# A decoder layer's expert mixer: normed and residual rows of tiles 2 and 3 kept in SBUF and copied by ScalarE

### Which function is being tuned?

```python
    x = x + (gate_ssd * y_ssd + gate_gla * y_gla) @ w_out
    hn = rmsnorm(x, norm2_w).reshape(b * l, D_MODEL)
    x = x + peer(hn, peer_w_q, peer_sub_keys, peer_u, peer_v).reshape(b, l, D_MODEL)
    ...
        best, pos = lax.top_k(cand, PEER_TOPK)
        idx = jnp.take_along_axis(cidx, pos, axis=-1)
        gate = jax.nn.softmax(best, axis=-1).astype(xb.dtype)
        hid = jax.nn.gelu(jnp.einsum('thkd,td->thk', expert_u[idx], xb), approximate=False)
        return jnp.einsum('thk,thkd->td', gate * hid, expert_v[idx])
```

### Which lines change?

For rounds 2 and 3 (`held`) the normed and residual rows are neither stored nor loaded. Sixteen ScalarE copies of 32 x 1024 (`hx`) write the four quarter layouts from the tile that the norm wrote; they are handed out two per pair of slots, eight from pair 3 of the previous round's last head on, and eight from its pair 7 on. The closing addition (`fadd`) reads the residual rows where they lie. Rounds 0, 1 and the samples are as before.

```diff
@@ second_half: strands of the second half
-               step([("hrt", 1, c)], 0, ("hn", 1, c), ("keep", 1, c)),
+               step([("hrt", 1, c)], 0, ("hn", 1, c), *([("keep", 1, c)] if c == 2 else [])),
@@
+def held(r):
+
+    return ROUNDS[r][0] == "t" and ROUNDS[r][1] >= 2
@@ peer_order
+    moves = []
...
-            if r + 1 < len(ROUNDS):
+            if r + 1 < len(ROUNDS) and not held(r + 1):
                 order.append(("xl", r + 1))
...
             order.append(("gelu", u, g))
             order.append(("diag", u, g))
-            if u == last_pair[r] and r + 1 < len(ROUNDS):
-                if g == 3:
-                    order.append(("hnl", r + 1, 0))
-                if g == 7 and ROUNDS[r + 1][0] == "t":
-                    order.append(("hnl", r + 1, 1))
+            if u == last_pair[r] and r + 1 < len(ROUNDS) and g in (3, 7):
+                half = g // 4
+                if held(r + 1):
+                    moves.extend(("hx", r + 1, 2 * half + i, k4) for i in range(2) for k4 in range(P // QUART))
+                elif not half or ROUNDS[r + 1][0] == "t":
+                    order.append(("hnl", r + 1, half))
+            if moves:
+                order.append(moves.pop(0))
...
             order.append(("front", u, g, 1))
+            if moves:
+                order.append(moves.pop(0))
             finish_pair(u, g)
@@ ScalarE
+                elif kind == "hx":
+                    r, tg, k4 = at
+                    act.wait_ge(hn_done, N[("hn", 1, ROUNDS[r][1] - 2)])
+                    act.wait_ge(dot_done, last_slot[r - 1] - (0 if tg >= 2 else 8))
+                    nc.scalar.copy(hnx[k4 * QUART:(k4 + 1) * QUART, tg, :], hn_of(ROUNDS[r][1] - 2)[tg * QUART:(tg + 1) * QUART, :]).then_inc(hx_done, 1)
@@ VectorE, dot
                     if u == first_unit[r] and s in (0, 8):
-                        dve.wait_ge(hn_here[s // 8], hn_loads(s // 8, r))
+                        if held(r):
+                            dve.wait_ge(hx_done, 16 * (r - 2) + 8 + s)
+                        else:
+                            dve.wait_ge(hn_here[s // 8], hn_loads(s // 8, r))
@@ VectorE, fadd
-                    dve.wait_ge(fx_here, 16 * (r + 1))
-                    v = fin[0:m, 0:512]
-                    last = nc.vector.tensor_tensor(v, v, ps[ACC[0]][0:m, :], ALU.add)
+                    dve.wait_ge(fx_here, x_loads(r))
+                    if r:
+                        dve.wait_ge(stored, 16 * r)
+                    x = x1_of(ROUNDS[r][1] - 2) if held(r) else fin[0:m, :]
+                    last = nc.vector.tensor_tensor(fin[0:m, 0:512], x[:, 0:512], ps[ACC[0]][0:m, :], ALU.add)
...
```

More of the change, by code:

```diff
@@ L1587, in kept_by @@
         tile_kind, c = ROUNDS[r]
-        return ("keep", c // 2, c % 2) if tile_kind == "t" else ("keep", 1, 2)
+        return ("keep", 1, 2) if tile_kind == "s" else ("hn" if c >= 2 else "keep", c // 2, c % 2)
     until(("sc", 0, 0))
@@ L1610, in tail_order @@
             waiting.remove(late)
-        if kind in ("hnl", "xl") and kept_by(task[1]) not in emitted:
+        if kind in ("hnl", "xl", "hx") and kept_by(task[1]) not in emitted:
             waiting.append(task)
@@ L1749, in stage_tail @@
         row_here = [sem(f"row_here{j}") for j in range(RING)]
-        dot_done, gelu_done, diag_done, used, placed_done, idx_done, rg_done = map(sem, ("dot_done", "gelu_done", "diag_done", "used", "placed_done", "idx_done", "rg_done"))
+        dot_done, gelu_done, diag_done, used, placed_done, idx_done, rg_done, hx_done = map(sem, ("dot_done", "gelu_done", "diag_done", "used", "placed_done", "idx_done", "rg_done", "hx_done"))
         fadd_done, fsq_done, fms_done, frt_done, fin_done, stored = map(
@@ L1781, in stage_tail @@
         pm_of = lambda u: N[("pm", u, 3)] // 4
-        hn_loads = lambda half, r: sum(16 * 8 if ROUNDS[q][0] == "t" else 16 * (P // NSAMP) for q in range(r + 1) if half == 0 or ROUNDS[q][0] == "t")
+        hn_loads = lambda half, r: sum(16 * 8 if ROUNDS[q][0] == "t" else 16 * (P // NSAMP) for q in range(r + 1) if not held(q) and (half == 0 or ROUNDS[q][0] == "t"))
+        x_loads = lambda r: 16 * sum(not held(q) for q in range(r + 1))
         MG_LAST = number[("mg", 0, KD - 1, 1)] + 1
@@ L1920, in _ @@
                     tile_kind, c = ROUNDS[r]
-                    sp.wait_ge(kept[c % 2 if tile_kind == "t" else 2], 32 * (1 + (c // 2 if tile_kind == "t" else 0)))
+                    sp.wait_ge(kept[c % 2 if tile_kind == "t" else 2], 32)
                     if r >= 1:
@@ L2552, in _ @@
                     dve.wait_ge(used, last_slot[r])
-                    dve.wait_ge(fx_here, 16 * (r + 1))
-                    v = fin[0:m, 0:512]
-                    last = nc.vector.tensor_tensor(v, v, ps[ACC[0]][0:m, :], ALU.add)
+                    dve.wait_ge(fx_here, x_loads(r))
[3 more added lines that the diff above has]
+                    last = nc.vector.tensor_tensor(fin[0:m, 0:512], x[:, 0:512], ps[ACC[0]][0:m, :], ALU.add)
                     if ROUNDS[r][0] == "t":
                         for lo in (0, P // 2):
-                            v = fin[lo:lo + P // 2, 512:D]
-                            last = nc.vector.tensor_tensor(v, v, ps[ACC[1]][P // 2 - lo:P - lo, :], ALU.add)
-                    else:
-                        v = fin[0:m, 512:D]
-                        last = nc.vector.tensor_tensor(v, v, ps[ACC[1]][0:m, :], ALU.add)
+                            last = nc.vector.tensor_tensor(fin[lo:lo + P // 2, 512:D], x[lo:lo + P // 2, 512:D], ps[ACC[1]][P // 2 - lo:P - lo, :], ALU.add)
+                    else:
+                        last = nc.vector.tensor_tensor(fin[0:m, 512:D], x[:, 512:D], ps[ACC[1]][0:m, :], ALU.add)
                     last.then_inc(fadd_done, 1)
```

### What does the profiler show before the change?

The page is one execution under the profiler, slowest core; times in us unless marked ns, Lnnn a source line. Parts: engine busy times, 40 slices in busy tenths (PEclk is TensorE's granted clock), DMA queues, the critical chain, the costliest instruction groups (busy, mean ns, idle before and its releaser), DMA issues.

```text
span 2343.5 us, 25653 instructions
## 1 busy us (share of the span) xinstructions
PE 1667.7 (71%) x8250; PEld 1013.0 (43%) x8266; DVE 1453.9 (62%) x3267; ACT 823.2 (35%) x2415; POOL 730.4 (31%) x789
## 2 busy tenths in 40 slices
PE   7888988989978999877689999793333332333334
PEld 5566556879966666643336774460000000000000
DVE  4667543575553899866656444656676775676764
ACT  4333221554322655444335211433223232232312
POOL 0222123000011333343323223434444443454441
PEclk9888999999989999988899999795555555555556
DMA  7243423445678999999999999999999999999996
GB/s 258 108 170 147 144 104 112 158 154 164 192 260 304 391 370 396 382 414 397 361 401 388 402 391 394 387 408 374 405 420 420 420 420 357 417 418 418 413 412 230
DMA packets 154712, 754.66 MB, mean 322 GB/s; under 512 B 22121, under 2 KB 48297, under 8 KB 85842
## 3 DMA queue, kind: packets, MB, share of 16 engines
q0 software_dynamic: 74880, 545.29, 58.2%
q1 hardware_dynamic: 79698, 207.72, 24.8%
HBM read 721.81 MB, written 31.07 MB: 321 GB/s over the span
## 4 chain that ended last, share of the span: by engine, by line
PE 33%; DMA 27%; DVE 12%; ACT 5%; issue 4%; POOL 2%; SPq 0%; POOLq 0%; DVEq 0%; ACTq 0%
DMA t_rows<-in_experts,t_idx 24%; PE bank L2590 12%; PE bank L2940 6%; DVE t_rows L2547 5%; PE bank L2633 3%; PE bank L2592 2%; PE bank L2593 2%; PE bank L2594 2%; PE bank L2602 2%; POOL t_rows L1976 1%; ACT t_diag L2251 1%; DMA wring<-in_w_gla 1%; DMA wring<-in_w_z 1%; DVE t_mixed L2345 1%; PE bank L2920 1%
## 5 line engine op out<-in xcount | busy, mean ns | idle before, releaser
L1976 POOL DMA_INDIRECT t_rows<-in_experts,t_idx x520 | 569.7, 1096 | 967.4 <-PE bank L2940 872.5
L2547 DVE CUSTOM_DVE_ANT_0 t_rows<-t_rows,t_hnx 128x1024 f32<-128x1024 f32 x520 | 630.9, 1231 | 359.9 <-DMA t_rows<-in_experts,t_idx 358.0
L2940 PE MATMUL bank<-t_rows,t_diag 128*32 128x512 f32 x2048 | 406.9, 868 | 525.4 <-ACT t_diag L2251 525.4
L2940 PEld LDWEIGHTS bank<-t_rows,t_diag 128*32 128x32 f32 x2048 | 49.5, 126 | 816.6 <-ACT t_diag L2251 768.6
L2241 ACT ACTIVATE t_gel<-t_hid 128x2 f32<-128x2 f32 x260 | 52.9, 203 | 827.9 <-DVE t_hid L2547 826.8
L2590 PE MATMUL bank<-t_xs,wring 128*128 128x256 f32 (+1 forms) x1024 | 245.4, 395 | 2.2 <-ACT t_last L2029 1.2
L2590 PEld LDWEIGHTS bank<-t_xs,wring 128*128 128x128 f32 x1024 | 196.1, 196 | 69.1 <-issue 41.4
L2251 ACT ACTIVATE t_diag<-t_spread_gates,t_gel 128x32 f32<-128x32 f32 (+1 forms) x520 | 138.5, 313 | 8.5
L1981 POOL CAST t_idx<-t_placed 128x16 uint32<-128x16 f32 x32 | 12.9, 402 | 305.4 <-ACT t_placed L2234 305.3
L2234 ACT COPY t_placed<-t_chosen 32x8 f32<-32x8 f32 x512 | 99.2, 194 | 14.2 <-DVE t_chosen L2321 8.5
L2330 DVE TENSOR_TENSOR whl<-wring,whl 128x1024 fp32r<-128x1024 f32 x51 | 62.1, 1223 | 59.8 <-ACT whl L2008 59.7
(11 more groups left out here) (477 smaller groups left out, 3059.1 us busy)
## 6 DMA issues: line engine op xcount, KB each, us to landing
wring<-in_w_merge SPq DMA_DIRECT2D x80, 512.0 KB, 6.0
wring<-in_w_z SPq DMA_DIRECT2D x32, 512.0 KB, 7.3
wring<-in_w_query SPq DMA_DIRECT2D x32, 512.0 KB, 7.8
ring<-in_w_ssd SPq DMA_DIRECT2D x4, 3072.0 KB, 12.1
wring<-in_w_ssd SPq DMA_DIRECT2D x24, 512.0 KB, 14.9
t_rows<-in_experts,t_idx POOLq DMA_INDIRECT x520, 13.2
s_sst<-in_state_ssd SPq DMA_DIRECT2D x4, 2048.0 KB
o_sssd<-s_sst SPq DMA_DIRECT2D x16, 512.0 KB, 2.7
```

What stands on the lines that cost most here:

```text
L1976: nc.gpsimd.indirect_dma_start(rows[:, n % RING, :], None, k.dram["experts"], bass.IndirectOffsetOnAxis(idx[:, u, col:col + 1], 0)).then_i ...
L2547: nc.vector.tensor_tensor_reduce(out=v, in0=v, in1=hnx[:, quarter(u, s), :], scale=1.0, scalar=0.0, op0=ALU.mult, op1=ALU.add, accum_out=h ...
L2940: last = nc.tensor.matmul(ps[bank][at:at + QUART, :], diag[:, (n + i) % DIAGS, :], rows[:, (n + i) % RING, D + half * 512:D + half * 512 + ...
```

### How fast was the old version?

| what | value |
| --- | --- |
| time, median of 3 | 2339.03 us |
| time of the profiled execution | 2345.4 us |
| its span in the profile | 2343.5 us |
| busy: TensorE, VectorE, ScalarE, GpSimd | 1667.7, 1453.9, 823.2, 730.4 us |
| expert gathers | 520, in a queue that moved 545.29 MB |
| DMA traffic in all | 754.66 MB |
| granted TensorE clock, span's mean | 0.797 |

### Did it help?

The kernel now needs 1.2% less time.

| | before | after |
| --- | --- | --- |
| median | 2341.73 us (4 runs, 2336.46 to 2344.93) | 2312.95 us (4 runs, 2309.98 to 2313.92) |
| ratio after / before | | 0.9877, 95% interval 0.9862 to 0.9891 |
| profiled execution, its span | 2345.4, 2343.5 us | 2312.6, 2310.8 us |
| DMA traffic | 754.66 MB | 747.32 MB |
| ScalarE busy | 823.2 us | 856.6 us |

The account below looks back on a forecast made before the run. The prediction took the expert gathers' DMA transfers to bound the second half; 26 us from two tile starts plus 1 for stores minus 2 for copies gave 25 us saved, so 2314 us, range 2303 to 2329.

Parts of the forecast that it names:

- the gathers' transfers set the length of the second half: From about 1580 us, transfers, not VectorE or ScalarE, set the gather loop's length: 20.15 us per eight gathers, about 416 GB/s.
- loads beside the gathers cost more engine time than their bytes: At second-half tile starts, sixteen normed-row loads cost more than their 1 MB would at the gathers' rate: 327 GB/s, share 1.02.
- About 13 us back at each of the two tile starts: Removing normed and residual loads regains about 13 us of 16.2 and 17.1 lost at second-half tile starts, 26 in all.
- 2 us in all charged for ScalarE's copies: Sixteen copies per tile, about 2.1 us per pair of slots, mostly absorbed by ScalarE idle time and outstanding gathers; 2 us charged.
- the copies fall on the loop now and then: Where copies meet softmax or placing copies, a pair exceeds its 5 us; over 13 us of outstanding gathers should mostly absorb it.
- 1 us for the 2 MB of stores left out before 1580 us: Before 1580 us, where TensorE leads the chain, the 2 MB no longer stored give 1 us.
- The strongest way to the other side: In the gather loop, most of 32 in-order copies (34 us) delay ring-freeing diagonals; engines run dry, gain lost, about 2346 us.

### Why was the prediction right, and what it mis-sized?

**The main cause.** The gain comes from the sixteen loads per tile that copied 32 normed rows each onto 32 neighbouring partitions. While they ran, the DMA engines were fully busy but moved about 290 GB/s instead of 420 (287 and 295 in the 14 us of each of the two groups of eight loads at the start of tile 3), and the loop of expert gathers, which the transfers bound, was held up. With these loads put back into the changed kernel, written to a buffer that nothing waits for, it took 2338.98 us instead of 2312.95; with them taken out and the residual rows left on their old way it took 2313.81 us.

**How much of it is bytes.** A slot is one gather of 128 expert rows with its dot product. At the start of token tile 3, 48 slots (368 to 416) took 136.79 us before and 121.87 us after. Loading the same 2.1 MB by four transfers over all 128 partitions brought 136.79 to 128.25 us, and so did the same sixteen transfers when each wrote every fourth partition (128.27). So of the 14.92 us, 8.5 are the price of the neighbouring partitions; an estimate from the rates agrees, as two times 14 us at 287 and 295 GB/s in place of 420 leave 3.6 MB unmoved, 8.6 us at 420. Taking the loads away altogether, with the residual load left in, brought it to 123.18 us: 5.07 us for bytes, against 5.0 us worked out from 2.1 MB at 418 GB/s. This takes ScalarE's copies, which only the second of these two kernels has, to cost nothing there. The residual load is the last 1.31 us, against 1.25 from its 0.52 MB. The three are successive differences and so must sum to 14.92; what bears them out is the 5.0 and the 1.25.

The Trainium skill, SBUF — State Buffer, section "Door 1: The DMA port swizzle", states that partitions 0 to 31 lie on 8 of the 16 ports by which DMA writes, and that 32 to 63 share them; four partitions in a row share one port. By that rule loads onto 32 neighbours crowd half of the ports, and every fourth partition reaches all 16. This case's runs agree in which loads are slow: 128.27 us against 136.79. They show that the partitions written decide; the ports themselves no trace here shows.

**Step by step.**
- That the gathers' transfers set the length of the second half, not VectorE or ScalarE: right where nothing disturbs the loop. Slots 416 to 464 took 121.64 and 121.65 us in the two kernels; after, the DMA share there was 1.01 at 419 GB/s, with VectorE busy for 85.81 us and ScalarE for 35.61.
- That loads beside the gathers cost more engine time than their bytes: right, but the forecast gave them "1 MB" per tile. Sixteen loads of 128 KB are 2.1 MB. The slip did not reach the sum, which was taken from the measured loss and not from bytes.
- About 13 us back at each of the two tile starts, and 2 us in all charged for ScalarE's copies, so 24 us net: mis-sized a little. The starts gave 13.6 and 14.9 us, 28.5 in all, with whatever the copies cost already in it. The 13 left 2 to 3 us of each loss to the output's store, which stays. At tile 3 all that is left of the loss is 0.2 us (121.87 against 121.65) if one counts slots 368 to 416, and 1.2 us (122.85) in slots 376 to 424; the store's 0.52 MB are 1.25 us at 418 GB/s.
- That the copies fall on the loop now and then: they do reach the chain of waits. Near the start of tile 3 it leaves the gathers from 1932 to 1962 us. In ScalarE's timeline the copies, the copies that place the chosen experts, the closing square and two loads of activation tables leave no gap worth the name from 1944 to 1963 us. The DMA share falls to 0.97 and the rate to 378 GB/s for 19 us, some 0.8 MB or 1.9 us less than at 420. That the buffers of the ring absorb most of this is argued from the 0.2 to 1.2 us above; no run leaves out both the copies and the loads, so the copies' own price is not shown.
- 1 us for the 2 MB of stores left out before 1580 us: not seen. Between slots 64 and 248 the two kernels differ by 0.73 us, and the kernel with every fourth partition, which stores all the rows, was faster there (650.16 us) than the changed one (651.40).
- The strongest way to the other side, that the in-order copies hold up the diagonals until the DMA engines run dry: it began (a share of 0.92 and 334 GB/s from 1953 to 1958 us), but by the slots counted above it cost 0.2 to 1.2 us at this tile start.

The forecast was 2314 us and the median 2312.95 us. The net gain forecast was 25 us and the measured one 28.8 us: 28.5 in place of 24 net from the tile starts, and nothing to be seen of the 1 us for the stores. The time came nearer to the forecast than the gain did, because the forecast started from 2339.03 us and the median of before is now 2341.73.

### What carries over to other kernels?

In a stretch where the DMA share is full, look at GB/s as well. Here a fall of the rate at a full share (327 GB/s at 1.02) meant that some transfers held up all others, and the loss was larger than their bytes; a fall with the share below 1 (334 GB/s at 0.92) meant that the engines had too little to do. Loads onto 32 neighbouring partitions beside a large stream were such transfers. Writing 128 partitions at once, or partitions spread over the range, brought back more than half of the loss (8.5 of 14.9 us), and keeping the rows on chip, copied by an engine with idle time, brought back 13.6 of it. At the start of tile 3 the copies left ScalarE idle time in four of the eight pairs of slots that have them. In the other four the ring of buffers seems to have covered for them; no run tries that alone.

### What did the runs show of the hardware that was not expected?

- Sixteen transfers of 32 x 4 KB cost the gathers 13.6 us at the start of tile 3 on neighbouring partitions (136.79 against 123.18 us) and 5.1 us on every fourth partition (128.27), with the same source rows and the same number of transfers. Four transfers of 512 KB were no better than sixteen of 128 KB (128.25 against 128.27 us).
- The slowdown was not confined to the loads' own queue. In 14 us of the loads onto neighbouring partitions their queue took 26.9% of the engines' time for 1.05 MB and the gathers' queue 75.6% for 2.97 MB, 287 GB/s in all. With the same loads on every fourth partition it was 19.0% for 1.05 MB and 82.5% for 4.78 MB, 417 GB/s in all.
